# Routing logits taken straight from the residual, and the first modulation computed in four quarters while K and Q are projected together

## The edit

Two places change. (1) The first modulation is summed in four quarters, each pass holding 512 columns of shift and 512 of scale. Weight chunks of K and Q alternate, K into the first four PSUM banks and Q into the other four, so that each quarter of the k-tiles is used for both as it comes; one Q tile is kept in parts, because the sums of the modulation need its bank, and the parts are added later. All 16 chunks of K and Q are loaded in the modulation passes, x ahead of them. The forget gate, the norms and the transposes of K and of Q move into V, and with them 15 pieces of the later modulation (16 before, from chunk 8 on); the next group takes 33 in place of 32. (2) The routing weights are multiplied by the scale vector, and a bias row is formed from the shift vector, in the output projection. The logits are then products of these weights with the transposed x1; the norm factor of each row is applied as the logits are copied from PSUM. ScalarE writes x1 times that factor to DRAM as the rows to be gathered, and scale and shift are applied when an item's rows are copied from PSUM after their transpose: 16 copies of 128x64 in place of two of 128x512. The choice of the experts is made for all four token tiles in one pass.

```diff
...
-ADA0_GROUPS = 2 * D // ADA
+ADA0_COLS = 512
+ADA0_GROUPS = D // ADA0_COLS
+ADA0_K = ADA0_COLS // P
 ADA0_RING = 4
+SUM_COLS = 2 * ADA0_K
...
+        q_parts = at("q_parts", [P, ADA0_GROUPS - 1, COLS], F32, B0 + 40960)
+        ada0_raw = at("ada0_raw", [P, ADA0_RING, 2, 2, ADA0_COLS], F32, B0)
...
+        route_ws = at("route_ws", [P, KT, SLOTS], F32, m_at[10])
...
-        for stage, (c0, c1, count) in enumerate(((WC, 18, KT), (0, 18, 2 * KT), (0, 30, 40), (0, 28, 40))):
+        for stage, (c0, c1, count) in enumerate(((16, 21, 15), (0, 18, 33), (0, 30, 40), (0, 28, 40))):
...
+            first_after = {(0, 4): (0, 1), (0, 6): (2, 3), (1, 1): (4,), (1, 2): (5,), (1, 5): (6,), (1, 6): (7,)}
+            for g in (2, 3):
+                first_after.update({(g, 0): (4 * g,), (g, 2): (4 * g + 1,), (g, 5): (4 * g + 2,), (g, 7): (4 * g + 3,)})
...
-            sp.wait_ge(h2_ready, 2 * TT)
+            sp.wait_ge(logitT_done, 1)
...
+            pool.dma_start(route_w[:, :, 0:NG], A["w_coarse"].rearrange("l (k p) g -> (l p) k g", p=P)).then_inc(route_w_in, 16)
+            for gr in range(NG):
+                pool.dma_start(route_w[:, :, NG + EPG * gr:NG + EPG * (gr + 1)],
+                               A["w_fine"][0, gr].rearrange("(k p) e -> p k e", p=P)).then_inc(route_w_in, 16)
+            pool.dma_start(route_b[0:1, 0:NG], A["b_coarse"]).then_inc(route_w_in, 16)
+            pool.dma_start(route_b[0:1, NG:], A["b_fine"].rearrange("l g e -> l (g e)")).then_inc(route_w_in, 16)
...
             for t in range(TT):
-                pool.wait_ge(h2_ready, 2 * (t + 1))
-                pool.dma_start(h2_dram[P * t:P * (t + 1), :], h2[:, t % 3, :]).then_inc(h2_stored[t % 3], 16)
-            for n in range(3):
-                pool.wait_ge(h2_stored[n], 32 if n == 0 else 16)
-
-            pool.wait_ge(h2T_done, 4 * TT)
+                pool.wait_ge(xn_ready, t + 1)
+                pool.dma_start(xn_dram[P * t:P * (t + 1), :], xn[:, t, :]).then_inc(xn_stored, 16)
+            pool.wait_ge(xn_stored, 16 * TT)
...
+            round_w(0, 0, 0)
+            round_w(1, 0, 0)
+            for g in range(ADA0_GROUPS):
+                modulate(4 * g)
+                modulate(4 * g + 1)
+                if g == 0:
+                    round_w(2, 0, 0)
+                round_w(4 * g + 3, 0, 0)
+                modulate(4 * g + 2)
+                modulate(4 * g + 3)
+                if g < ADA0_GROUPS - 1:
+                    for c in range(4 * g + 4, 4 * g + 7):
+                        round_w(c, 0, 0)
+
+                    act.wait_ge(w_used, WRING + 4 * g + 4)
+                    act.activation(q_parts[:, g, :], psum[:, 7, :], ACT.Copy).then_inc(q_part_out, 1)
...
+                        if c == 17:
+                            take_z(zst, z0)
+                            take_z(v_sb, z0 + 1, TT - 1, TT)
+                        if c == 19:
+                            for h in range(HG):
+                                take_heads(kT, h, h, head_cols[:, 1:2])
+                        if c == 20:
+                            forget_log()
+                            for h in range(HG):
+                                if h == 2:
+                                    forget_round()
+                                take_heads(qT, HG + h, h, head_cols[:, 0:1])
...
+            for k in range(KT):
+                act.wait_ge(x1T_done, k + 1)
+                if k >= 4:
+                    act.wait_ge(logit_pairs, (k - 4) // 2 + 1)
+                act.activation(x1T[:, k % 4, :], psum[:, 4 + k % 2, :], ACT.Copy).then_inc(x1T_out, 1)
+                if k in (1, 2, 3, 5):
+                    square_x1(N_OUT - 1, (1, 2, 3, 5).index(k))
+            act.wait_ge(logitT_done, 1)
+            act.activation(logitT[:, :], psum[:, 0, :], ACT.Copy).then_inc(logitT_out, 1)
+
+            act.wait_ge(r2_ready, 1)
             for t in range(TT):
-                if t > 0:
-                    take_logitT(t - 1)
-                for q in range(4):
-                    act.wait_ge(h2T_done, 4 * t + q + 1)
-                    act.activation(h2T[:, t % 2, 4 * q:4 * q + 4, :], psum[:, q, :].rearrange("p (k s) -> p k s", k=4), ACT.Copy).then_inc(h2T_out, 1)
-            take_logitT(TT - 1)
+                act.activation(xn[:, t, :].rearrange("p (k q) -> p q k", k=KT), x1[:, t, :].rearrange("p (q k) -> p q k", k=KT), ACT.Copy,
+                               scale=r2[:, t:t + 1]).then_inc(xn_ready, 1)
...
+            def take_x(n, first, last):
+
+                if first == 0:
+                    act.wait_ge(xgT_done, n + 1)
+                for k in range(first, last):
+                    act.activation(xT[:, k, :], psum[:, 2 + k // 8, SLOTS * (k % 8):SLOTS * (k % 8 + 1)], ACT.Identity,
+                                   scale=scale_p[:, k:k + 1], bias=shift_p[:, k:k + 1]).then_inc(xT_out, 1)
...
+                take_x(i + 1, 0, 4)
 
                 act.wait_ge(uvT_done, i + 1)
                 uT = psum[:, 5, :].rearrange("p (f w s) -> p f w s", w=2, s=SLOTS)[:, :, 0, :]
                 act.activation(sig[:, :, :], uT, ACT.Exp, scale=-1.0).then_inc(sig_exp, 1)
+                take_x(i + 1, 4, KT)
...
+                h0 = ADA0_K * (g - 1)
+                if k == 1:
+                    mod0(g - 1)
+                if k in (2, 3):
+                    split_h(h0 + k - 2)
+                if k in (5, 6):
+                    split_h(h0 + k - 3)
+                if k in (9, 12):
+                    split_w(4 * g + (k - 9) // 3, 0)
+                if g == 1 and k in (4, 7):
+                    split_w(2 + k // 7, 0)
+                if g > 1 and k in (0, 4):
+                    split_w(4 * g - 2 + k // 4, 0)
...
+            mod0(ADA0_GROUPS - 1)
+            split_w(14, 0)
+            split_h(12)
+            split_h(13)
+            split_w(15, 0)
+            split_h(14)
+            split_h(15)
+
+            def join_parts(chain):
+
+                dve.wait_ge(q_part_out, ADA0_GROUPS - 1)
+                chain(dve.tensor_tensor(q_parts[:, 0, :], q_parts[:, 0, :], q_parts[:, 1, :], ALU.add))
+                chain(dve.tensor_tensor(q_parts[:, 0, :], q_parts[:, 0, :], q_parts[:, 2, :], ALU.add))
+                wait_z(dve, 1, TT - 1)
+
+                dve.wait_ge(z_out, 3 * TT - 1)
+                dve.tensor_tensor(v_sb[:, TT - 1, :], q_parts[:, 0, :], psum[:, 7, :], ALU.add).then_inc(z_out, 1)
...
+                        if c == 17:
+                            square_heads(z0, zst, body)
+                        if c == 18:
+                            norm_heads(0, zst)
+                            join_parts(body)
+                            square_heads(z0 + 1, v_sb, body)
+                        if c == 19:
+                            norm_heads(1, v_sb)
...
-            dve.wait_ge(row2_in, 32)
-            for t in range(TT):
-                if t == 3:
-
-                    dve.wait_ge(h2_stored[0], 16)
-                    dve.wait_ge(h2T_done, 4)
-
-                h2v = h2[:, t % 3, :].rearrange("p (k q) -> p q k", k=KT)
-                x1v, scale_v, shift_v = (v.rearrange("p (q k) -> p q k", k=KT) for v in (x1[:, t, :], scale2[:, :], shift2[:, :]))
-                for half in range(2):
-                    ks = slice(KT // 2 * half, KT // 2 * (half + 1))
-                    chain(dve.scalar_tensor_tensor(h2v[:, :, ks], x1v[:, :, ks], r2[:, t:t + 1], scale_v[:, :, ks], ALU.mult, ALU.mult))
-                    dve.tensor_tensor(h2v[:, :, ks], h2v[:, :, ks], shift_v[:, :, ks], ALU.add).then_inc(h2_ready, 1)
...
+            dve.wait_ge(logit_done, 1)
+            halves = psum[:, 1, :].rearrange("p (t w) -> p t w", w=P)
+            chain(dve.tensor_copy(logit[:, :, :], halves[:, :, 0:NG + NE]))
+            chain(dve.tensor_tensor(logit[:, :, :], logit[:, :, :], halves[:, :, SLOTS:SLOTS + NG + NE], ALU.add))
+            chain(dve.tensor_tensor(logit[:, :, :], logit[:, :, :], r2[:, :].unsqueeze(2).broadcast_to([P, TT, NG + NE]), ALU.mult))
+            chain(dve.tensor_tensor(logit[:, :, :], logit[:, :, :], route_bias[:, :].unsqueeze(1).broadcast_to([P, TT, NG + NE]), ALU.add))
+
+            def best_of(src, top, idx):
+
+                for t in range(TT):
+                    ins = dve.max(top[:, t, :], src[:, t, :])
+                chain(ins)
...
+            for c in range(2 * WC):
+                for k in (2 * (c // 2), 2 * (c // 2) + 1):
+                    pe.wait_ge(act_split, k + 1)
+                    project(k, c % 2, 0, c, lambda t: None, bank=TT * (c % 2))
+                if c % 4 == 3 and c < 2 * WC - 1:
+                    sum_ada0(c // 4 + 1)
...
+                        elif 33 <= step <= 36:
+                            forget(4 * (step - 33), 4 * (step - 32))
...
+            def logits(pair):
+
+                if pair == 0:
+                    pe.wait_ge(route_scaled, 1)
+                    pe.wait_ge(mix_out, TT * N_OUT + 1)
```

(104 more changed lines are left out.)

318 lines of the change are left out of this document (160 added, 158 removed).

## The computation

```python
c_act = jax.nn.silu(c)
mod = c_act @ w_ada[l] + b_ada[l]                       # 2048 x 12288
sh1, sc1, g1, sh2, sc2, g2 = jnp.split(mod[:, None, :], 6, axis=-1)
h = rms_norm(x, norm1_w[l]) * (1.0 + sc1) + sh1
z = h @ w_in[l]                                         # 2048 x 7176: q, k, v, forget, q, k, v, gate
...
mix = jnp.concatenate([o_a, o_b], axis=-1) @ w_out[l]   # attention and retention, 8 heads each
x = x + g1 * mix
h2 = rms_norm(x, norm2_w[l]) * (1.0 + sc2) + sh2
y = hierarchical_moe(h2.reshape(B * S, D), w_coarse[l], b_coarse[l], w_fine[l], b_fine[l], w1[l], w3[l], w2[l])
x = x + g2 * y.reshape(B, S, D).astype(x.dtype)

def hierarchical_moe(h, w_coarse, b_coarse, w_fine, b_fine, w1, w3, w2):
    p_group = jax.nn.softmax(hf @ w_coarse + b_coarse, axis=-1)         # 4 groups
    g_sel = jnp.argmax(p_group, axis=-1)
    fine_all = jnp.einsum('nd,gde->nge', hf, w_fine) + b_fine           # 8 experts in each
    fine = jnp.take_along_axis(fine_all, g_sel[:, None, None], axis=1)[:, 0]
    top_p, top_e = lax.top_k(jax.nn.softmax(fine, axis=-1), TOP_K)      # 2 experts of the group
    ...
    return (jax.nn.silu(x_i @ w1[e]) * (x_i @ w3[e])) @ w2[e]           # of the rows of each expert
```

## Where the time went without the edit

| What | Value |
|---|---|
| Time, median of 3 | 2191.22 us (2190.71 to 2193.64) |
| The profiled execution: its own time, its span | 2194.76 us, 2192.8 us |
| Busy in the span: PE, DVE, ACT | 1973.3, 1210.9, 472.3 us |
| Chain that ended last: weights of the experts (m_raw) by DMA | 32% of the span |
| DMA rate in the slices of the expert loop (slice 22 on, each 54.8 us) | 393 to 416 GB/s, share 9 tenths |
| Expert weights, loads of 1024 KB | 396 |
| Step of the modulation sum on DVE, 128x1024 (L1082) | 1.28 us |
| Rounding and splitting of a weight chunk (ACT L782, DVE L1065) | 1.06 us, 1.22 us |
| The same DVE split in a stretch where TensorE alone bounds the projection | at 998.82, 1004.25 and 1009.69 us: 5.4 us for a chunk of 24 products |
| Square and sum of one token tile for the head norm (DVE L1146, L1147) | 0.70 us + 0.70 us |
| Norm scale on GpSimd (L641, L642), and applying it on DVE (L1156) | 0.98 + 3.86 us, 2.30 us |

### One profiled run, no edit

One profiled execution on the slowest core, in us unless ns is written; L12 is line 12 of the kernel. 1 busy time (PEld: TensorE's weight loads), 2 busy tenths in 40 slices (PEclk: granted clock), 3 DMA queues, 4 the chain that ended last, 5 costly groups with the idle time before them and its releaser, 6 DMA issues.

```text
span 2192.8 us, 25579 instructions
## 1 busy us (share of the span) xinstructions
PE 1973.3 (90%) x9063; PEld 1174.2 (54%) x9063; DVE 1210.9 (55%) x1313; ACT 472.3 (22%) x704; POOL 107.4 (5%) x164
## 2 busy tenths in 40 slices
PE   2679999999999989999769999989899999999997
PEld 2457787788788868778643333333333333333332
DVE  5947456545665755433544555545545554554555
ACT  5242422232224222522201111111111111111111
POOL 2001000000000000200000000000000000000000
PEclk8789999999999999999879999999999999999997
DMA  9936275345656654724439999999999999999995
GB/s 373 379 117 208 70 260 191 98 163 197 204 173 210 222 173 173 240 93 148 179 115 416 408 412 408 408 400 399 410 404 400 406 414 401 395 410 403 399 412 222
DMA packets 133756, 630.97 MB, mean 288 GB/s; under 512 B 14112, under 2 KB 14216, under 8 KB 80064
## 3 DMA queue, kind: packets, MB, share of 16 engines
q1 hardware_dynamic: 126640, 602.98, 71.8%
q0 software_dynamic: 7056, 27.18, 3.8%
HBM read 628.49 MB, written 11.57 MB: 292 GB/s over the span
## 4 chain that ended last, share of the span: by engine, by line
PE 51%; DMA 35%; DVE 9%; issue 2%; ACT 1%; POOL 1%; SPq 1%; DVEq 0%; POOLq 0%; ACTq 0%
DMA m_raw<-in_w 32%; PE psum L1509 10%; PE psum L1511 10%; PE psum L1510 10%; PE psum L1799 9%; PE psum L1788 3%; DMA ada_raw<-in_w_ada 3%; DVE ada_acc L1082 2%; PE psum L1827 2%; PE psum L1560 1%; PE psum L1586 1%; PE psum L1684 1%; PE psum L1696 1%; DVE h L1340 1%; DVE ada_acc L1128 1%
## 5 line engine op out<-in xcount | busy, mean ns | idle before, releaser
L1799 PE MATMUL psum<-m_raw,xT 128*64 128x512 f32 x1056 | 513.9, 606 | 70.2 <-DMA m_raw<-in_w 60.0
L1800 PE MATMUL psum<-m_raw,xT 128*64 128x512 f32 x1056 | 516.3, 608 | 0.0
L1509 PE MATMUL psum<-w_hi,act_hi 128*128 128x512 f32 x1152 | 466.5, 405 | 25.1 <-DVE act_lo L1060 7.8
L1511 PE MATMUL psum<-w_hi,act_lo 128*128 128x512 f32 x1152 | 453.9, 394 | 0.0
L1510 PE MATMUL psum<-w_lo,act_hi 128*128 128x512 f32 x1152 | 453.6, 394 | 0.0
L1441 DVE TENSOR_TENSOR x<-x,psum 128x1024 f32<-128x1024 f32 x264 | 322.0, 1221 | 205.0 <-PE psum L1788 204.9
L1799 PEld LDWEIGHTS psum<-m_raw,xT 128*64 128x64 f32 x1056 | 122.1, 136 | 324.4 <-issue 322.2
L1065 DVE TENSOR_TENSOR w_lo<-w_raw,w_hi 128x1024 fp32r<-128x1024 f32 x144 | 175.8, 1222 | 185.3 <-ACT w_hi L782 183.6
L1509 PEld LDWEIGHTS psum<-w_hi,act_hi 128*128 128x128 f32 x1152 | 219.3, 190 | 77.9 <-DVE w_lo L1065 9.4
L1511 PEld LDWEIGHTS psum<-w_hi,act_lo 128*128 128x128 f32 x1152 | 219.2, 190 | 47.9
L1510 PEld LDWEIGHTS psum<-w_lo,act_hi 128*128 128x128 f32 x1152 | 219.5, 190 | 43.6
(11 more groups left out here) (264 smaller groups left out, 1472.7 us busy)
## 6 DMA issues: line engine op xcount, KB each, us to landing
m_raw<-in_w SPq DMA_DIRECT2D x396, 1024.0 KB, 23.5
ada_raw<-in_w_ada SPq DMA_DIRECT2D x128, 512.0 KB, 4.3
w_raw<-in_w_in SPq DMA_DIRECT2D x112, 512.0 KB, 4.6
ada_raw<-in_w_ada SPq DMA_DIRECT2D x32, 1024.0 KB, 9.9
w_raw<-in_w_out SPq DMA_DIRECT2D x32, 512.0 KB, 3.8
x_st<-in_x SPq DMA_DIRECT2D x4, 1024.0 KB, 15.8
x<-in_x POOLq DMA_DIRECT2D x4, 1024.0 KB, 14.2
h_dram<-h POOLq DMA_DIRECT2D x4, 1024.0 KB, 7.9
```

Of the source, the lines that this page charges most:

```text
L1509: mm(psum[:, t, :], act_hi[:, k, tok], wh, start=k == 0, stop=False)
L1511: m = mm(psum[:, t, :], act_lo[:, k, tok], wh, start=False, stop=k == KT - 1)
L1799: mu = mm(psum[0:SLOTS, 4, :], xT[:, k, :], m_raw[c][:, cols], start=k == 0, stop=k == KT - 1)
L1800: mv = mm(psum[SLOTS:P, 4, :], xT[:, k, :], m_raw[c + 1][:, cols], start=k == 0, stop=k == KT - 1)
```

## Forecast, written ahead of the run

The expert loop was taken as bound by its weights' DMA, some 400 GB/s, behind a serial chain. 2191 less 17 us in routing and 14 us in the prologue gave 2160 us, 8 times in 10 between 2144 and 2175.

## Timing with the edit

Change in run time: -1.5%.

The changed kernel takes 2159.26 us, the median of 4 runs (2158.54 to 2160.48), against 2191.86 us for the kernel before (2190.71 to 2193.64): a ratio of 0.985, 95% interval 0.9834 to 0.9865, or 32.6 us less. The profiled execution has a span of 2157.0 us where before had 2192.8.

The account below looks back on a forecast made before the run.

Parts of the forecast that it names:

- What is saved ahead of the loop reaches the end.: Before the expert loop: the chain is serial, so savings in either part reach the end almost in full.
- Without the h2 passes (31 us on VectorE) TensorE transposes x1 and forms the logits in about 20 us.: Routing: TensorE transposes x1 from about 1063 us; sixteen ScalarE copies near 0.6 us and the products make about 20 us.
- The choice of experts takes about 11 us.: Routing: choosing experts for all four token tiles takes about 11 us, giving ranks near 1095 us.
- The normed rows are written beside that.: Routing: writing the normed rows runs beside the logits and the choice of experts, with no time of its own.
- Behind the ranks nothing shortens.: Routing, from the ranks to the first expert product: no time saved there.
- The output projection pays 1 or 2 us.: Output projection: the bias products cost 1 or 2 us.
- More loads put the last modulation sum near 131 us, with DMA full.: Prologue: eight more chunks of w_in, 4 MB at 404 GB/s, move the last sum from 121 to near 131 us.
- K and Q are done near 159 us.: Prologue: after the last sum four chunks of 5.4 us remain, so both projections are done near 159 us.
- V is bound by VectorE for about 57 us, up to the last copy of Q's heads.: V: norms, joining, forget gate, splits and some ten modulation pieces take VectorE about 57 us where TensorE has 22.
- Attention starts near 217 us, 14 us earlier.: End of the prologue: the first attention step comes near 217 us instead of 231, 14 us earlier.
- What comes sooner into V comes sooner out of it.: Prologue into attention: unstated in the forecast, implied by its sum, which takes 14 us off the total for attention starting earlier.
- The slower rival: V VectorE-bound over 90 us, and routing weights delaying the first addition to x1: near 2200 us; chance of slower 0.04.

Follow-up runs that it names:

- the prologue's part alone: Kernel before with modulation in quarters, K and Q together and the new spread of pieces in V, routing as before: 2181.30 us, ratio 0.996.
- the routing's part alone: Kernel before with logits from x1, norm factor, scale and shift applied at copies, one-pass choice of experts, old prologue: 2172.10 us, ratio 0.992.
- the last four runs: Changed kernel with exponential ahead of two copies, 15 VectorE sums left out, one forget product of three, one Q product of three: 2158.22, 2157.92, 2157.81, 2157.35 us.

## Afterwards

### Why the prediction was right, and where its steps were not

The forecast was 2160 us from 17 us in the routing and 14 us in the prologue. Measured were 2159.26 us, with 19.0 us and 13.6 to 14.8 us in the traces. Both totals were met in part by luck, because steps that were missed in either part offset each other. **The cause of the 32.6 us is two gains in series ahead of an expert loop that only starts earlier:** with the prologue's part alone the kernel took 2181.3 us (9.5 us less, 14.1 in its trace, where the last addition of the output projection to the residual x1 comes that much earlier), with the routing's part alone 2172.1 us (18.7 us less), while the loop itself took 1055.4 us before and 1053.5 us after.

- *What is saved ahead of the loop reaches the end.* Right. The first expert product came 33.9 us earlier and the span ended 35.8 us earlier. The 544 small copies, 169 us of ScalarE, cost the loop nothing that can be seen: it takes 1054.0 us with the prologue's part alone, which does not have them, and 1053.6 us with the routing's part alone, which has.
- *Without the h2 passes (31 us on VectorE) TensorE transposes x1 and forms the logits in about 20 us.* Right, a little less: 1049.5 to 1066.2 us, 16.7 us.
- *The choice of experts takes about 11 us.* Too long: in one pass it took 6.1 us, where four passes of 2.7 us took 10.8 before.
- *The normed rows are written beside that.* This is the step that failed. They are written by ScalarE, in four copies of 3.75 us, and the exponential that the gates need is queued behind them, so VectorE waits 7.34 us. This miss and the one before it offset each other: the forecast had the ranks (each token's place in the queue of its expert) 27.6 us behind the last addition to x1, and so, with the 3.7 us from there to the count of the items, the count 31.3 us behind it. The ranks started 21.3 us behind it, the count 29.8. With the exponential moved ahead of two copies the stretch from the last addition to the first expert product shortened by only 2.2 us, because TensorE's ranks, 1073.8 to 1080.0 us, ran beside that wait and ended just before it.
- *Behind the ranks nothing shortens.* Right: from the count of the items to the first expert product 21.15 us before and 21.24 us after.
- *The output projection pays 1 or 2 us.* Wrong in sign: it gained 1.9 us with the routing's part alone, at the ends of the column blocks. TensorE's wait at the first end fell from 3.19 to 0.36 us, while the waits at the second grew from 0.9 to 2.4 us. The loops were also unrolled there, and no run has that alone. The sum itself slips here too: 1112.5 less 1095 is 17.5 us, and less 1 or 2 us it is 15.5 to 16.5, not 17.
- *More loads put the last modulation sum near 131 us, with DMA full.* The second step that failed: it came at 142.2 us. DMA was as full as forecast until 112 us (share 1.00 to 1.02), but no engine waited for a load. The bound was TensorE, which now has products for K and Q in each quarter, 24.9 us of them, and 5.4 us of handing over: the copy of the part of Q that is kept, the sum, the scaling, the rounding, the splitting. With two thirds of Q's products left out the last sum came at 135.1 us and was released by VectorE. Behind each handing over the first products of a quarter take 0.43 us each and the later ones 0.23, and the granted clock is 0.89 over 84 to 114 us, which is part of the period of 30.3 us.
- *K and Q are done near 159 us.* It was 168.3, a consequence of that.
- *V is bound by VectorE for about 57 us, up to the last copy of Q's heads.* The third step that failed. That mark was 230.4 us before; in the changed kernel the last two of these copies start at 209.7 us, some 42 us behind the end of K and Q. So V was mis-sized by about 15 us in this stretch, and not VectorE alone sets it. With 15 of its sums left out, 19.2 us of work, the first scores came no sooner (216.05 against 215.60 us). With two thirds of the forget products left out, 7.3 us of TensorE's work, they came 2.1 us sooner, counted from the modulation sums, and TensorE then waited 3.74 us for VectorE. The forecast had left the 48 forget products (four steps of 2.77 us) out of V.
- *Attention starts near 217 us, 14 us earlier.* The number is right by luck. The last copies of Q's heads come about 20 us earlier, the first scores 18.4 us (215.6 instead of 234.0 us), but the first row maximum only 12.9 us (222.0 instead of 234.9 us). Between them VectorE works off five pieces of the later modulation and waits for the loads of three: 6.4 us from scores to row maximum, where it was 0.9 before. The forecast had the pieces at 1.28 us each and their loads at nothing. With the sums left out and the loads kept, the 6.4 us fell to 2.6 and the last addition to x1 came 3.0 us earlier.
- *What comes sooner into V comes sooner out of it.* This is implied in the sum and holds in part. With Q's products cut to a third, K and Q were done 10.9 us earlier, the first scores 9.9, the row maximum 8.0, the last addition 4.0. TensorE waited 4.42 us there, and its granted clock behind that wait was 0.50 from 216 to 224 us, where the changed kernel has 1.00.
- *The slower rival: V over 90 us, or the routing weights holding up x.* Neither came. From the end of K and Q to the first row maximum it takes 53.7 us, and x had landed by 903 us, ahead of the first addition at 909.5 us.

The Trainium skill, "TensorE: Matmul & The Clock Gate", section "What's actually happening", says that throttled is the default state and that activity releases the throttle, with 1.2 and 2.4 GHz as the two levels. By that rule the trace agrees: behind each handing over the products run at the lower level (0.43 us) and then at the higher (0.23 us).

Two limits of this account. No run moved the pieces away from the first row maximum or left out their loads, so what these waits cost is read from the traces and not from a time. And the two medians add up to 28.1 us of 32.6, and the traces of single executions differ from each other by about 2 us in the same stretch. Gains under 2 us are therefore read from the distance of two marks in one trace. The totals of the last four runs, 2157.35 to 2158.22 us, do not differ clearly from one another or from 2159.26.

### What to carry to other kernels

Work moved to an idle engine has to be placed in that engine's queue: four copies on a ScalarE that was 22% busy made VectorE wait 7 us, because one small exponential stood behind them. The same holds for filler work: sums of 1.28 us each, with their loads through two buffers, stood ahead of the first row maximum in VectorE's program, and it came 5.5 us later behind the scores than before. Leaving out a sum does not leave out the wait for its load, so look at what an experiment keeps. Before work is moved into a stage, add up every engine there, with everything else that moves along. And when a forecast total is met, the marks between are still to be checked: here misses cancelled in the routing and in V.

### What the hardware showed that was not expected

ScalarE's scaled copy of 128x2048 float32 has two prices in one kernel. With both sides contiguous it takes 1.99 us. As the copy to the rows for the gather, which reads in order and writes each number 128 numbers from the last, it takes 3.75 us. Here are the views of the two source lines (count, shortest, median and longest in ns, first and last start, shape), of the kernel before and of the changed one:

```profile
L759 ACT ACTIVATE x_st<-x_st,rstd x4: 1985/1987/1987, 18.4 to 30.4; 128x2048 f32<-128x2048 f32 x4
```

```profile
L1040 ACT ACTIVATE xn<-x,r x4: 3732/3749/3789, 1066.8 to 1077.5; 128x2048 f32<-128x2048 f32 x4
```

The Trainium skill, "ScalarE: Activation LUTs", section "What ACT_TABLE_LOAD costs", gives about 1990 ns for an instruction of this length with one operand per partition; the first row agrees, and the second, strided, is 1.9 times that. The Trainium skill, "SBUF — State Buffer", section "Door 1: The DMA port swizzle", says that each access that crosses to a new line of 16 bytes pays a penalty; every write of this copy does, and the trace agrees in kind. No run here changed the order of the numbers alone. VectorE showed the like before the change. Its passes over 128x1024 that made h2, the modulated rows for the gather, in this order took 1.9 to 2.0 us; the modulation sums over as many numbers in plain order took 1.28.
